# Group B's scores as plain fp32 quarters of the array, its units in twos, and the gate projection GB behind K7

**Trace summary.** How to read it: one execution, slowest core, us unless ns; L and a number is a source line. 1 busy time by engine, 2 the same in 40 slices (tenths; PEclk the granted TensorE clock), 3 DMA queues, 4 the chain that set the end, 5 groups by cost and what they waited for, 6 DMA issues and landing times.

```text
span 184.1 us, 3197 instructions; the slowest of 8 cores (180.6 to 184.1 us)
## 1 busy us (share of the span) xinstructions
PE 173.5 (94%) x1206; PEld 152.8 (83%) x1206; DVE 118.5 (64%) x230; ACT 115.3 (63%) x205; POOL 48.0 (26%) x35
## 2 busy tenths in 40 slices
PE   7859999999999999999999999999999699998991
PEld 7749999999999898888788888877888568887890
DVE  0337469699799922895797948993205696767302
ACT  3249599900293687644779799942699789951300
POOL 2900000059300002000000323651259703853000
PEclk9996999999999999999999999999999999999999
DMA  3899999970017182029579973699106640020003
GB/s 74 176 272 313 194 295 302 329 278 1 4 24 203 24 324 116 0 67 390 123 237 180 301 265 126 226 288 279 45 16 168 215 174 0 4 113 4 0 0 116
DMA packets 12590, 28.82 MB, mean 157 GB/s; under 512 B 1336, under 2 KB 4128, under 8 KB 11296
## 3 DMA queue, kind: packets, MB, share of 16 engines
q1 hardware_dynamic: 12576, 28.64, 52.3%
HBM read 28.07 MB, written 0.56 MB: 156 GB/s over the span
## 4 chain that ended last, share of the span: by engine, by line
PE 77%; ACT 7%; DMA 5%; DVE 4%; issue 3%; SPq 1%; DVEq 0%; ACTq 0%
PE ps L1158 24%; PE ps L1105 15%; PE ps L1107 14%; PE ps L1106 14%; DMA vf_raw<-w_vf_in 5%; PE ps L1101 5%; PE ps L1352 3%; ACT w_hi L506 2%; PE ps L1252 1%; PE ps L1171 1%; DVE small L817 1%; ACT L713 1%; ACT L686 1%; ACT L568 1%; DVE prob_high L1025 1%
## 5 line engine op out<-in xcount | busy, mean ns | idle before, releaser
L1158 PE MATMUL ps<-vf_hi,hT_hi 128*128 128x256 f32 (+1 forms) x128 | 36.1, 290 | 2.9 <-DVE vf_lo L871 2.2
L506 ACT CAST w_hi<-w_raw 128x1024 fp32r<-128x1024 f32 (+1 forms) x32 | 30.4, 989 | 13.6 <-DVE x_sq L803 7.7
L1158 PE MATMUL ps<-vf_lo,hT_hi 128*128 128x256 f32 (+1 forms) x128 | 36.0, 288 | 0.2 <-DVE vf_lo L871 0.2
L1158 PE MATMUL ps<-vf_hi,hT_lo 128*128 128x256 f32 (+1 forms) x128 | 35.9, 288 | 0.0
L809 DVE TENSOR_TENSOR w_lo<-w_raw,w_hi 128x1024 fp32r<-128x1024 f32 (+1 forms) x24 | 26.9, 1164 | 7.9 <-ACT w_hi L506 7.8
L1158 PEld LDWEIGHTS ps<-vf_hi,hT_hi 128*128 128x128 f32 x128 | 24.5, 195 | 3.3 <-DVE vf_lo L871 2.4
L1105 PE MATMUL ps<-w_hi,hT_hi 128*128 128x512 f32 x64 | 25.5, 399 | 0.0
L1107 PE MATMUL ps<-w_hi,hT_lo 128*128 128x512 f32 x64 | 25.0, 391 | 0.0
L1106 PE MATMUL ps<-w_lo,hT_hi 128*128 128x512 f32 x64 | 24.9, 390 | 0.0
L1158 PEld LDWEIGHTS ps<-vf_lo,hT_hi 128*128 128x128 f32 x128 | 24.4, 194 | 0.4 <-DVE vf_lo L871 0.4
L1158 PEld LDWEIGHTS ps<-vf_hi,hT_lo 128*128 128x128 f32 x128 | 24.4, 194 | 0.0
(11 more groups left out here) (168 smaller groups left out, 357.6 us busy)
## 6 DMA issues: line engine op xcount, KB each, us to landing
w_raw<-w_main_in SPq DMA_DIRECT2D x10, 1024.0 KB, 6.7
w_raw<-w_out_in SPq DMA_DIRECT2D x4, 1024.0 KB, 8.1
xs<-xT_in SPq DMA_DIRECT2D x15, 256.0 KB, 8.6
vf_raw<-w_vf_in SPq DMA_DIRECT2D x8, 260.0 KB, 9.2
h_spare<-c_rows_dram SPq DMA_DIRECT2D x8, 256.0 KB, 9.2
kv_raw<-xqT_in SPq DMA_DIRECT2D x2, 512.0 KB, 12.3
w_raw<-w_sm_in SPq DMA_DIRECT2D x2, 512.0 KB, 5.2
h_spare<-c_rows_dram SPq DMA_DIRECT2D x8, 128.0 KB, 8.2
```

The source lines that it names most:

```text
L506: nc.scalar.copy(w_hi[SLOT[chunk]][:, ks, 0:c], w_raw[:, ks, 0:c]).then_inc(s_whi, 1)
L1158: mm = nc.tensor.matmul(dst, (hT_hi, hT_hi, hT_lo)[term][:, t, k, :], (vf_hi, vf_lo, vf_hi)[term][:, k, cols_v], start=(k == 0 and term == ...
```

**Old kernel.**

| what | value |
|---|---|
| time, median of 3 runs | 184.79 us (184.38 to 185.23) |
| profiled execution: its time / span of the slowest core | 185.8 / 184.1 us |
| spans of the 8 cores | 180.6 to 184.1 us |
| TensorE busy | 173.5 us (94%) |
| VectorE / ScalarE / GpSimd busy | 118.5 / 115.3 / 48.0 us |
| 142.5 to 147.5 us: TensorE busy | 3.50 of 5.00 us |
| 147.5 to 165 us: TensorE / VectorE / ScalarE busy | 17.25 / 12.74 / 15.02 of 17.50 us |
| 165 to 180 us: TensorE / VectorE / ScalarE busy | 14.45 / 6.45 / 2.46 of 15.00 us |
| bias and minimum of a high unit (VectorE, 128x1024) | 1.23 us |
| exponential of a high unit (ScalarE) / reading its sum | 1.15 / 0.19 us |
| cast of a quarter of an output weight half (ScalarE, 128x1024) | 1.03 us |
| copy of 128x512 turned probabilities (ScalarE / VectorE) | 0.59 / 0.69 us |
| loading a function table (ScalarE) | 1.28 us |
| granted TensorE clock, 110 us to the end | 1.00 |

**Reference program.**

```python
h = rms_norm(x, norm_gain)
qa, ka, va, ga, qb, kb, vb, gb, fb = split(h @ w_in)       # x is 1024 x 1024
qa, ka, qb, kb = rms_norm per head of 64
ya = window_attention(qa, ka, va, sinks, rel_table)        # group A: window of 128
log_f = log_sigmoid(fb + b_forget); c = cumsum(log_f)
s = qb @ kb.T / sqrt(64) + c[t] - c[s], keys after the query masked
yb = softmax(s) @ vb                                       # group B: 8 heads, causal
y = concat(ya * silu(ga), yb * silu(gb))
out = x + y @ w_out
```

**Modification.**

- Group B's scores are fp32 products of 64 rows by 64 columns of the array. Two units, m and m+1, go together: four quarters (two heads of two units) are issued one behind another for each half of the keys. The turned keys are kept once, in fp32, and their low parts are no longer made; the query is no longer put into a block-diagonal form.
- The units' order is four low ones, then four high ones. Their score banks alternate, and in the odd pairs of heads the two heads change sides.
- The probabilities of a high unit are turned in 16 pieces of 64 rows, of alternating row halves, instead of 8 of 128 rows.
- The projection GB moves from behind K5 to behind K7, with the turning of K7 and of the first two low units inside it.
- Both gates' sigmoids are taken as (1 + tanh(z/2))/2.
- WO0 takes the keys' weight slot and WO1 that of GB; WO0's low part is made on VectorE instead of GpSimd.
- The orders on ScalarE and VectorE are written out anew.

```diff
-SLOT = {"V": 0, "K": 1, "SM": 0, "QA": 0, "QB": 0, "GA": 0, "GB": 0, "WO0": 0, "WO1": 1}
-BEFORE = {"SM": "V", "QA": "SM", "QB": "QA", "GA": "QB", "GB": "GA", "WO0": "GB", "WO1": "K"}
-
-PROJ = ["K0", "SM", "K1", "QA", "K2", "QB", "K3", "GA", "K4", "K5", "GB", "K6", "K7"]
+SLOT = {"V": 0, "K": 1, "SM": 0, "QA": 0, "QB": 0, "GA": 0, "GB": 0, "WO0": 1, "WO1": 0}
+BEFORE = {"SM": "V", "QA": "SM", "QB": "QA", "GA": "QB", "GB": "GA", "WO0": "K", "WO1": "GB"}
+
+PROJ = ["K0", "SM", "K1", "QA", "K2", "QB", "K3", "GA", "K4", "K5", "K6", "K7", "GB"]
 
 NORMED = ["K0", "KA", "K1", "QA", "K2", "QB", "K3", "K4", "K5", "K6", "K7"]
 
-BANK = {"SM": 2, "QA": 3, "QB": 5, "GA": 2, "GB": 6}
+BANK = {"SM": 2, "QA": 3, "QB": 5, "GA": 2, "GB": 7}
...
-UNITS = [(0, 0), (1, 0), (2, 0), (0, 1), (3, 0), (1, 1), (2, 1), (3, 1)]
-
-GATE_STEPS = [5, 7, 8, 9]
-Y_STEPS = [7, 9, 10]
+UNITS = [(p, u) for u in range(2) for p in range(NP)]
...
+        def is_high(m):
+            return UNITS[m][1] == 1
+
+        def side(m, r):
+
+            return half_rows(r ^ UNITS[m][0] % 2)
 
         def prob_b(m):
-            return (prob_high if UNITS[m][1] else prob_low)[kind_no(m) % 2]
-
-        def score_bank(u):
-            return ps[:, 0:2, :] if u else ps[:, 2:3, :]
+            return (prob_high if is_high(m) else prob_low)[m % 2]
+
+        def score_bank(m):
+            odd = m % 2
+            return ps[:, 2 * odd:2 * odd + 2, :] if is_high(m) else ps[:, 2 + 4 * odd:3 + 4 * odd, :]
 
         def pv_T(p):
-            return ps[:, 6 + p % 2, p // 2 * P:(p // 2 + 1) * P]
+            return ps[:, 6, p * P:(p + 1) * P]
...
-            pool.wait_ge(s_cum, 1)
-            pool.wait_ge(s_toepw, 16)
-            nc.gpsimd.memset(f32(qb_hi[:, :, :, :]), 0.0).then_inc(s_qbz, 1)
-            nc.gpsimd.memset(f32(qb_lo[:, :, :, :]), 0.0).then_inc(s_qbz, 1)
...
-            def split_out_lo(chunk):
-                for pair in range(4):
-                    ks, s = slice(2 * pair, 2 * pair + 2), SLOT[chunk]
-                    pool.wait_ge(s_whi, split_no(chunk, pair))
-                    nc.gpsimd.tensor_tensor(w_lo[s][:, ks, :], w_raw[:, ks, :], f32(w_hi[s][:, ks, :]),
-                                            ALU.subtract).then_inc(s_wolo, 1)
-
             for i in range(6):
                 mask_c(i)
 
             mask_c(6)
-            split_out_lo("WO0")
             mask_c(7)
-            split_out_lo("WO1")
+            for pair in range(4):
+                ks = slice(2 * pair, 2 * pair + 2)
+                pool.wait_ge(s_whi, split_no("WO1", pair))
+                nc.gpsimd.tensor_tensor(w_lo[0][:, ks, :], w_raw[:, ks, :], f32(w_hi[0][:, ks, :]),
+                                        ALU.subtract).then_inc(s_wolo[1], 1)
...
+                elif name == "QB":
+                    act.wait_ge(s_cum, 1)
+                    act.wait_ge(s_toepw, 16)
+                    nc.scalar.activation(qb_T[:, :, :], src, ACT.Copy, scale=G_b).then_inc(s_turned, 1)
+                else:
+                    nc.scalar.copy(kT[:, int(name[1]), 0:NP, :], src).then_inc(s_turned, 1)
+
+            def tanh(i, name, dst):
+                act.wait_ge(s_hxr, 1)
                 act.wait_ge(s_proj, proj_no(name))
-                nc.scalar.activation(dst, ps[:, BANK[name], :], ACT.Sigmoid,
-                                     scale=x_r[:, NT + REV:NT + REV + 1]).then_inc(s_sig, 1)
+                nc.scalar.activation(dst, ps[:, BANK[name], :], ACT.Tanh, scale=half_xr).then_inc(s_sig, 1)
...
+            split_hi("WO0", range(3))
+            square("K7")
+            store_turned("K6")
+            root("K7")
+            nc.scalar.activation(warm, x_r[:, 0:1], ACT.Exp)
             exp_scores(0)
-            nc.scalar.activation(warm, x_r[:, 0:1], ACT.Sqrt)
-            square("K7")
+            exp_scores(1)
+            store_turned("K7")
+            split_hi("WO0", [3])
             store_probs(0)
-            root("K7")
-            store_turned("K6")
+            store_probs(1)
+            exp_scores(2)
+            exp_scores(3)
+            tanh(1, "GB", sig_b)
+            store_probs(2)
+            store_probs(3)
             store_y_hi(0)
-            store_turned("K7")
-            nc.scalar.activation(warm, x_r[:, 0:1], ACT.Exp)
-            exp_scores(1)
-            for s in range(2, NH + 3):
-                if 3 <= s < NH + 2:
-                    store_probs(s - 2)
-                if s in GATE_STEPS:
-                    store_gate_T(GATE_STEPS.index(s) + 1)
-                if s < NH:
-                    exp_scores(s)
-                if 4 <= s < 8:
-                    split_hi("WO1", [s - 4])
-                if s in Y_STEPS:
-                    store_y_hi(Y_STEPS.index(s) + 1)
+            split_hi("WO1", [0])
+            exp_scores(4)
+            store_probs(4)
+            exp_scores(5)
+            store_gate_T(1)
+            split_hi("WO1", [1])
+            store_probs(5)
+            exp_scores(6)
+            store_gate_T(2)
+            store_y_hi(1)
+            exp_scores(7)
+            store_probs(6)
+            store_gate_T(3)
+            store_y_hi(2)
+            split_hi("WO1", [2])
+            store_probs(7)
+            store_gate_T(4)
+            store_y_hi(3)
+            split_hi("WO1", [3])
             store_y_hi(4)
...
+            def split_out_lo(chunk, pairs):
+                for pair in pairs:
+                    ks, s = slice(2 * pair, 2 * pair + 2), SLOT[chunk]
+                    dve.wait_ge(s_whi, split_no(chunk, pair))
+                    nc.vector.tensor_tensor(w_lo[s][:, ks, :], w_raw[:, ks, :], f32(w_hi[s][:, ks, :]),
+                                            ALU.subtract).then_inc(s_wolo[0], 1)
...
-            def store_turned_lo(name):
-                dve.wait_ge(s_thi, normed_no(name))
-                src = turned_bank(name)
-                if name == "QB":
-                    dve.wait_ge(s_qbz, 2)
-                    for r in range(2):
-                        for u in range(2):
-                            last = nc.vector.scalar_tensor_tensor(
-                                out=qb_lo[half_rows(r), :, u, half_rows(r)], in0=src[half_rows(r), :, half_rows(u)],
-                                scalar=G_b[half_rows(r)], in1=f32(qb_hi[half_rows(r), :, u, half_rows(r)]),
-                                op0=ALU.mult, op1=ALU.subtract)
-                    last.then_inc(s_tlo, 1)
-                else:
-                    t = int(name[1])
-                    nc.vector.tensor_tensor(hT_lo[:, t, 0:NP, :], src, f32(hT_hi[:, t, 0:NP, :]),
-                                            ALU.subtract).then_inc(s_tlo, 1)
...
-                    out=gate[:, :], in0=ps[:, BANK[name], :], scalar=x_r[:, NT + REV:NT + REV + 1], in1=sig,
-                    op0=ALU.mult, op1=ALU.mult).then_inc(s_gate, 1)
+                    out=gate[:, :], in0=sig_b if i else sig_a, scalar=1.0, in1=ps[:, BANK[name], :], op0=ALU.add, op1=ALU.mult).then_inc(s_gate, 1)
...
+            split_out_lo("WO0", range(2))
             sum_squares("K7")
             scaled("K7")
-            store_turned_lo("K6")
-            bias_scores(1)
-            store_turned_lo("K7")
-            bias_scores(2)
-            store_y_lo(0)
+            split_out_lo("WO0", [2])
             scale_gate(0)
             scale_gate(1)
-            for s in range(3, NH + 3):
-
-                if s < NH - 1:
-                    bias_scores(s)
-                if s - 2 < NH and UNITS[s - 2][1]:
-                    store_probs(s - 2)
-                if s == NH - 1:
-                    bias_scores(s)
-                if s <= NH:
-                    scale_gate(s - 1)
-                if s in Y_STEPS:
-                    store_y_lo(Y_STEPS.index(s) + 1)
-                if UNITS[s - 3][1]:
-                    store_weighed(s - 3)
+            bias_scores(2)
+            bias_scores(3)
+            split_out_lo("WO0", [3])
+            set_gates(1, "GB", gate_b)
+            store_y_lo(0)
+            scale_gate(2)
+            scale_gate(3)
+            bias_scores(4)
+            bias_scores(5)
+            scale_gate(4)
+            store_probs(4)
+            bias_scores(6)
+            store_weighed(4)
+            store_probs(5)
+            bias_scores(7)
+            scale_gate(5)
+            store_weighed(5)
+            store_y_lo(1)
+            store_probs(6)
+            scale_gate(6)
+            store_weighed(6)
+            store_y_lo(2)
+            scale_gate(7)
+            store_probs(7)
+            store_y_lo(3)
+            store_weighed(7)
             store_y_lo(4)
...
-            own("GB")
             turn_gate(0)
             keys(6)
             turn_normed("K5")
 
+            def quarter(m, r, half):
+                p, u = UNITS[m]
+                return nc.tensor.matmul(score_bank(m)[side(m, r), half, :], qb_T[half_rows(r), p, half_rows(u)],
```

(230 more changed lines are left out.)

88 lines of the change are left out of this document (39 added, 49 removed).

**Outcome.** New time over old: 1.028, so slower.

The changed kernel takes 190.41 us (median of 4 runs, 190.35 to 190.47) against 185.01 us before: ratio 1.028 (95% interval 1.022 to 1.034), so by the ratio it is slower by 5.2 us. The prediction was 183.4 us, faster.

The account below looks back on a forecast made before the run. TensorE was taken as the limit from about 124 us to the last product; -3.9 (scores) + 0.5 (turning) - 1.5 (K7's norms) + 3.6 (new waits) = -1.3 us gave 183.4 us, range 180.8 to 187.0 us.

Parts of the forecast that it names:

- The quarters run at the same time, 3.9 us less: Scores of all eight units on TensorE: column and row halves overlap, so 5.5 us instead of 9.4 us.
- The rival: Scores on TensorE: row halves do not overlap, 10 us instead of 5.5 us, time 187.5 us; chance of slower 0.22.
- Turning in 16 small pieces costs 0.5 us more: High units' probabilities on TensorE: turning costs between as much as before and twice that (0.9 us a unit); 0.5 us added.
- K7's norms hide behind GB, the wait of 1.5 us goes: TensorE's wait at K7's norms, hidden by projection GB in the new order: 1.5 us less.
- About 2 us idle for the first high exponential: TensorE idles about 2 us: ScalarE's exponential stands behind two copies and two casts, with only four low weighings meanwhile.
- About 2.5 us for the second gate's turning: Ahead of the second high weighing, TensorE waits about 2.5 us for a scaling behind unit 7's bias and a copy.
- waits around units 2 and 3: New waits of TensorE around the low units 2 and 3: 0.5 us.
- I take 1.4 us off for what overlaps: Deduction from the 5.0 us of new TensorE waits for overlap: 1.4 us off, leaving 3.6 us.

**Why the prediction was wrong.**

The main cause of the 5.2 us lost: the new orders on ScalarE and VectorE made TensorE wait 7.6 us behind the last key tile (3.5 us for the first high unit's probabilities, 2.7 and 0.8 us for scalings of the gate, 0.6 us in small ones) where it had waited 2.2 us, and TensorE's granted clock fell to half behind the long waits. With products that nobody reads in the two long waits the clock stayed up and the time fell from 1.028 to 1.007 of the kernel before: 3.9 us were the clock's (1.8 to 5.9 us by the intervals; core by core, from the first high scores to the last product, TensorE took 33.5 us in place of 35.1 to 38.7 us). With only the order of the same work mended, so that the waits came back to 2.2 us and the clock held, it came to 0.972, another 6.5 us, of which the rows give 5.4 us as the length of the waits.

- "The quarters run at the same time, 3.9 us less": right. The scores of all eight units cost 5.8 us instead of 9.4 us, 3.6 us less, in column and row halves alike. The rival, that row halves would not overlap, so that the scores cost 10 us and the time is 187.5 us (its own terms give 183.4 + 4.5 = 187.9 us), did not happen, though the time ended on its side.
- "Turning in 16 small pieces costs 0.5 us more": wrong in sign, and small. One high unit's took 0.65 us instead of 0.87 us, about 0.9 us less for four.
- "K7's norms hide behind GB, the wait of 1.5 us goes": right, the trace after has no wait there.
- "About 2 us idle for the first high exponential": mis-sized, 3.5 us. The prediction read ScalarE's list only, and that list by itself gives the 2 us: ScalarE had done its weight cast at 151.0 us and then waited 1.45 us for VectorE. The bias stood on VectorE behind the low part of y, which waits for a cast on ScalarE, which stands behind copies that wait for TensorE: scores done at 147.7 us, bias begun at 151.2 us.
- "About 2.5 us for the second gate's turning": right, 2.7 us. The prediction had none for the fourth gate, 0.8 us: VectorE's scaling for it took 1.97 instead of 0.35 us beside a subtraction on GpSimd. For waits around units 2 and 3 it had 0.5 us, and 0.3 us were measured there.
- "I take 1.4 us off for what overlaps": wrong, and with nothing behind it. The waits lie one behind another on the one engine that sets the end; they came to 7.6 us where 5.0 us stood before the deduction and 3.6 us in the sum.
- The step that failed most is one that the prediction did not have: it took the clock as given. In the kernel before the clock stood at 1.00 from 110 us on, with one wait of 1.5 us in it. Here, behind 3.5 us and 2.7 us, it fell to 1.2 GHz, and work of 1.87 us took 3.6 us. The Trainium skill ("TensorE: Matmul & The Clock Gate", "What's actually happening") says that the throttled clock is the default and that TensorE's activity releases it; the traces agree, with 1.00 through the filled waits and, on the slowest core, 0.52 and 0.50 in stretches of 5 us behind the empty ones.

The sum with what was measured: -3.6 for the scores, -0.9 for the turnings, 7.6 - 2.2 = +5.4 for waits, +3.9 for the clock: +4.8 us, against +5.2 us measured. The clock's term is known to some 2 us only.

What stays open: why waits of the same length let the clock fall on some cores and not on others. In the changed kernel the clock fell on all eight cores behind the wait of 3.5 us, but only on five behind the one of 2.7 us; with one wait of 2.2 us left it fell on six; and with four entries of the orders moved, and waits of 0.5, 1.4, 0.4 and 0.5 us, four of eight cores kept it through the units (178.3 to 180.5 us) and four did not (181.2 to 182.9 us).

**What to carry to other kernels.**

Where TensorE is busy nine tenths of the time, a change that takes work from it is worth what the other engines' queues let it be: follow each new wait through every queue that it passes, two engines back, and add the waits up, since on one engine they do not overlap. Give a long wait of TensorE two terms, one for its length and one for the clock that may fall behind it (here, with waits of 3.5 and 2.7 us in one kernel, 1.6 to 5.2 us by core), and measure the second by filling the wait with products that nobody reads. When the work is right and the time is not, change the order before giving up the work: here the same instructions took 1.028 or 0.972 of the time before.

**What the runs showed of the hardware.**

- Four fp32 products of 64 x 64 quarters, two on each half of the rows with different moving data, run at the same time: eight of 512 columns took 1.87 us, where a full-width one of 512 columns costs 0.85 us by the 0.21 us for 128 in the kernel before (eight of them in 1.70 us). So eight cost a little more than two full-width ones, not eight times one.
- VectorE's scaling of a 128x128 tile with both tensors in SBUF took 2.40 us instead of 0.35 us when it began beside GpSimd's subtraction of 2.35 us, and ended with it. Moved out of GpSimd's way it took 0.35 us. The same happened in other orders: 2.38 us where the subtraction had begun 0.11 us earlier, and 1.97 us in the changed kernel where it had begun 0.61 us earlier. A bias, which reads one tensor in PSUM and one in SBUF, kept its 1.20 us beside such a subtraction (in the changed kernel, at 151.21 us beside 151.07 us). The Trainium skill ("SBUF — State Buffer", "SBUF: two separate sides") says that of a VectorE instruction with two SBUF inputs and a GpSimd instruction that reads SBUF, whichever starts first has a shared pair of ports for its whole length, and the other blocks; the traces agree. One such instruction in a critical place made TensorE wait 2.2 us, and on six of eight cores its clock fell behind that.
